# The additions of the dilated rotations on the vector engine instead of GpSimd, the keys' scaling in a step of its own

### Which function is being tuned?

```python
def apply_rope(x, cos, sin):
    half = x.shape[-1] // 2
    xf = x.astype(jnp.float32)
    x1, x2 = xf[..., :half], xf[..., half:]
    c, s = cos[:, :, None, :], sin[:, :, None, :]
    return jnp.concatenate([x1 * c - x2 * s, x2 * c + x1 * s], axis=-1).astype(x.dtype)

def dilated_branch(qkv, cos, sin, q_norm_g, k_norm_g):
    B, S, _ = qkv.shape
    n_heads = DIL_GROUPS * DIL_HEADS_PER_GROUP
    q, k, v = (t.reshape(B, S, n_heads, DIL_HEAD_DIM) for t in jnp.split(qkv, 3, axis=-1))
    q = apply_rope(rms_norm(q, q_norm_g), cos, sin)
    k = apply_rope(rms_norm(k, k_norm_g), cos, sin)
    ...
```

### Which lines change?

Each vector step `d_rope` now also does the two additions, behind its products and after waiting for them. GpSimd's `d_rope` is gone; a new step `d_scale`, once per group, scales the keys. It waits for the key step of the vector engine and for GpSimd's own inverse root. The transposes of the queries and ScalarE's copies into `stg` now wait for the vector engine's step, the transposes of the keys for `d_scale`.

```diff
--- before.py
+++ after.py
@@ -152,7 +152,7 @@
     for g in range(GROUPS):
         b = 20 + 6 * g
         put(b, ("d_rs", g, 0), ("d_rope", g, 0))
-        put(b + 2, ("tr", "dq", 2 * g), ("tr", "dq", 2 * g + 1), ("d_rs", g, 1), ("d_rope", g, 1))
+        put(b + 2, ("tr", "dq", 2 * g), ("tr", "dq", 2 * g + 1), ("d_rs", g, 1), ("d_rope", g, 1), ("d_scale", g))
         put(b + 4, ("tr", "dk", 2 * g), ("tr", "dk", 2 * g + 1))
         put(b + 5, *scores(g, 0))
         put(b + 6, *scores(g, 1))
@@ -765,8 +765,8 @@
                     pe.wait_ge(*{
                              "mqn": lambda: after("vector", ("q_rope", t), layer), "mqp": lambda: after("gpsimd", ("q_rope", t), layer),
                              "mkn": lambda: after("vector", ("k_norm",), layer),
-                             "dq": lambda: after("gpsimd", ("d_rope", i // 2, 0), layer),
-                             "dk": lambda: after("gpsimd", ("d_rope", i // 2, 1), layer)}[what]())
+                             "dq": lambda: after("vector", ("d_rope", i // 2, 0), layer),
+                             "dk": lambda: after("gpsimd", ("d_scale", i // 2), layer)}[what]())
                 src = {"q": lambda h: hd(qn, t, h), "qg": lambda h: hd(qg, t, h), "k": lambda h: hd(kn, t, h),
                        "mqn": lambda h: mq[:, t, h * QK:h * QK + HD], "mqp": lambda h: mq[:, t, (h + 1) * QK - P:(h + 1) * QK],
                        "mkn": lambda h: kv[:, t, h * 2 * HD:h * 2 * HD + HD],
@@ -1026,7 +1026,7 @@
 
                         act.wait_ge(*full(("tr", "mkp", 0), layer))
                     else:
-                        act.wait_ge(*after("gpsimd", ("d_rope", (i - 1) // 3, 0) if i % 3 == 1 else ("d_rope", i // 3 - 1, 1), layer))
+                        act.wait_ge(*after("vector", ("d_rope", (i - 1) // 3, 0) if i % 3 == 1 else ("d_rope", i // 3 - 1, 1), layer))
                 elif what == "z" and i != A:
                     act.wait_ge(*full(("yT", {C: A, B: C}[i], 1), layer))
                 elif what == "gate":
@@ -1563,7 +1563,11 @@
                 s4 = stg.rearrange("p t (h d) -> p t h d", h=H)
                 g4 = gate.rearrange("p t (h d) -> p t h d", h=H)
                 tt(g4, s4, rg[name][0].unsqueeze(2).broadcast_to([P, NT, H, HD]), ALU.mult)
-                tt(s4, s4, rg[name][1].unsqueeze(2).broadcast_to([P, NT, H, HD]), ALU.mult).then_inc(part("vector", step), 1)
+                own_next(tt(s4, s4, rg[name][1].unsqueeze(2).broadcast_to([P, NT, H, HD]), ALU.mult), layer)
+                n = HD // 2
+                x, v = (b.rearrange("p t (h d) -> p (t h) d", h=H) for b in (gate, stg))
+                tt(x[:, :, 0:n], x[:, :, 0:n], v[:, :, n:HD], ALU.add)
+                tt(x[:, :, n:HD], x[:, :, n:HD], v[:, :, 0:n], ALU.add).then_inc(part("vector", step), 1)
 
             n3 = nmx.rearrange("p a t h -> p a (t h)")[:, 1:, :]
             d3 = den.rearrange("p a t h -> p a (t h)")[:, 1:, :]
@@ -1813,7 +1817,7 @@
                 pool.wait_ge(*block_taken(unit_of("dil", i), layer))
                 if g > 0:
 
-                    pool.wait_ge(*(after("gpsimd", ("d_rope", g - 1, 1), layer) if k else after("scalar", ("soft", max(g - 2, 0), 1), layer)))
+                    pool.wait_ge(*(after("gpsimd", ("d_scale", g - 1), layer) if k else after("scalar", ("soft", max(g - 2, 0), 1), layer)))
                 ss, r = d_part[d_slot(i)], d_root[d_slot(i)]
                 if k == 0:
                     own_next(tc(r, ss, "eps_hd", ALU.add), layer)
@@ -1822,19 +1826,11 @@
                     last = inverse_root(r, ss, 1.0 / HD, layer)
                 last.then_inc(part("gpsimd", step), 1)
 
-            def d_rope(step, layer):
-                _, g, k = step
-                pool.wait_ge(*after("vector", step, layer))
-                n = HD // 2
-                x = gate.rearrange("p t (h d) -> p (t h) d", h=H)
-                v = stg.rearrange("p t (h d) -> p (t h) d", h=H)
-                tt(x[:, :, 0:n], x[:, :, 0:n], v[:, :, n:HD], ALU.add)
-                last = tt(x[:, :, n:HD], x[:, :, n:HD], v[:, :, 0:n], ALU.add)
-                if k == 1:
-
-                    own_next(last, layer)
-                    for t in range(NT):
-                        last = tt(heads(gate[:, t, :]), heads(gate[:, t, :]), per_head(d_root[2][:, t, :]), ALU.mult)
+            def d_scale(step, layer):
+                pool.wait_ge(*after("gpsimd", ("d_rs", step[1], 1), layer))
+                pool.wait_ge(*after("vector", ("d_rope", step[1], 1), layer))
+                for t in range(NT):
+                    last = tt(heads(gate[:, t, :]), heads(gate[:, t, :]), per_head(d_root[2][:, t, :]), ALU.mult)
                 last.then_inc(part("gpsimd", step), 1)
 
             def d_out(step, layer):
@@ -1846,7 +1842,7 @@
             parts = {"evict_branch": evict, "norm": norm, "m_tables": m_tables, "d_tables": d_tables, "lat_norm": lat_norm, "kpe": kpe,
                      "q_rs": q_rs, "q_rope": q_rope, "k_rs": k_rs, "dn_gc": dn_gc,
                      "dn_ss": dn_ss, "dn_M": dn_M,
-                     "dn_dec": dn_dec, "dn_o": dn_o, "dn_on": dn_on, "d_rs": d_rs, "d_rope": d_rope, "d_out": d_out}
+                     "dn_dec": dn_dec, "dn_o": dn_o, "dn_on": dn_on, "d_rs": d_rs, "d_scale": d_scale, "d_out": d_out}
             for s in (*bank_free, *bank_full):
                 pool.sem_inc(s, OPEN)
             nc.gpsimd.memset(heads(qgT[:, 0, :])[:, :, 0:CH], 0.0).then_inc(start["zeros"], 1)
```

### What does the profiler show before the change?

One profiled execution on the slowest core, in us unless ns is written; L12 is line 12 of the kernel. 1 busy time (PEld: TensorE's weight loads), 2 busy tenths in 40 slices (PEclk: granted clock), 3 DMA queues, 4 the chain that ended last, 5 costly groups with the idle time before them and its releaser, 6 DMA issues.

```text
span 847.9 us, 13534 instructions
## 1 busy us (share of the span) xinstructions
PE 820.5 (97%) x5260; PEld 692.0 (82%) x5260; DVE 563.4 (66%) x730; ACT 487.6 (58%) x1070; POOL 222.2 (26%) x207
## 2 busy tenths in 40 slices
PE   7998999999999999999999899998999999999998
PEld 6986888778888888888888778877888888888886
DVE  5467868947576467485655868598674755866753
ACT  5777575638466555344458773846664846444541
POOL 0052103424434002241103520045070330116020
PEclk9999999999999999999999999999999999999999
DMA  8564535344424435356455463445353443364651
GB/s 230 183 193 154 174 102 149 113 137 150 127 80 146 141 106 178 120 182 215 137 171 165 138 196 103 150 129 170 100 150 101 149 131 97 122 198 141 189 192 50
DMA packets 69974, 124.21 MB, mean 146 GB/s; under 512 B 7197, under 2 KB 14487, under 8 KB 69911
## 3 DMA queue, kind: packets, MB, share of 16 engines
q1 hardware_dynamic: 69488, 123.29, 47.0%
q10 hardware_dynamic: 423, 0.06, 0.0%
HBM read 122.29 MB, written 1.05 MB: 145 GB/s over the span
## 4 chain that ended last, share of the span: by engine, by line
PE 79%; DVE 7%; ACT 5%; POOL 4%; DMA 2%; issue 1%; POOLq 0%; ACTq 0%; SPq 0%; DVEq 0%
PE bank L688 20%; PE bank L690 20%; PE bank L689 20%; PE bank L820 3%; PE bank L792 2%; PE bank L774 2%; PE bank L882 2%; DVE w_lo L1286 1%; PE bank L893 1%; DVE at L1496 1%; PE bank L718 1%; PE bank L801 1%; DVE dn L1395 1%; ACT w_hi L1008 1%; DMA raw<-in_w_in 1%
## 5 line engine op out<-in xcount | busy, mean ns | idle before, releaser
L1286 DVE TENSOR_TENSOR w_lo<-raw,w_hi 128x1024 fp32r<-128x1024 f32 (+4 forms) x240 | 299.9, 1284 | 119.3 <-ACT w_hi L1008 117.5
L688 PE MATMUL bank<-w_hi,hT 128*128 128x512 f32 (+2 forms) x800 | 317.1, 396 | 3.5 <-ACT at L1078 2.5
L690 PE MATMUL bank<-w_hi,hT 128*128 128x512 f32 (+2 forms) x800 | 309.4, 387 | 0.0
L689 PE MATMUL bank<-w_lo,hT 128*128 128x512 f32 (+2 forms) x800 | 308.8, 386 | 0.0
L1008 ACT ACTIVATE w_hi<-raw 128x1024 fp32r<-128x1024 f32 (+4 forms) x240 | 234.5, 1017 | 62.7 <-PE bank L690 56.6
L688 PEld LDWEIGHTS bank<-w_hi,hT 128*128 128x128 f32 x800 | 151.2, 189 | 32.5 <-ACT at L1078 3.0
L690 PEld LDWEIGHTS bank<-w_hi,hT 128*128 128x128 f32 x800 | 151.1, 189 | 29.9
L689 PEld LDWEIGHTS bank<-w_lo,hT 128*128 128x128 f32 x800 | 151.3, 189 | 26.6
L1675 POOL TENSOR_TENSOR sm<-sm,tab 128x8 f32<-128x8 f32 (+2 forms) x44 | 49.3, 1120 | 205.8 <-ACT dn L1190 87.7
L1239 ACT ACTIVATE at<-at,sm 128x128 f32<-128x128 f32 (+1 forms) x64 | 32.8, 514 | 65.3 <-DVE sm L1531 50.8
L688 PE MATMUL bank<-w_hi,yT 128*128 128x512 f32 (+1 forms) x136 | 54.0, 397 | 6.9 <-DVE w_lo L1286 5.5
(11 more groups left out here) (202 smaller groups left out, 979.4 us busy)
## 6 DMA issues: line engine op xcount, KB each, us to landing
raw<-in_w_in SPq DMA_DIRECT2D x168, 512.0 KB, 4.3
raw<-in_w_branch SPq DMA_DIRECT2D x24, 512.0 KB, 4.5
raw<-in_w_out SPq DMA_DIRECT2D x16, 512.0 KB, 4.3
raw<-in_w_in SPq DMA_DIRECT2D x8, 384.0 KB, 4.4
raw<-in_w_in SPq DMA_DIRECT2D x8, 320.0 KB, 4.2
raw<-in_mla_w_kv_b SPq DMA_DIRECT2D x8, 256.0 KB, 2.8
raw<-in_mla_w_q_b SPq DMA_DIRECT2D x4, 384.0 KB, 3.5
xs<-in_x SPq DMA_DIRECT2D x2, 512.0 KB, 5.0
```

The costliest lines, as they stand in the source:

```text
L688: mm(o, src[0][:, a, tok], hi[:, k, :], start=starts and p == k == 0, stop=False)
L689: mm(o, src[0][:, a, tok], lo[:, k, :], start=False, stop=False)
L690: last = mm(o, src[1][:, a, tok], hi[:, k, :], start=False, stop=ends(u, p) and k == k1 - k0 - 1)
L1286: tt(view(w_lo, q % SPLIT, k1 - k0, n), view(raw, q % RAW, k1 - k0, n), view(w_hi, q % SPLIT, k1 - k0, n).bitcast(F32), ALU.subtract).then ...
```

### How fast was the old version?

| | before |
|---|---|
| time, median of 3 runs | 846.99 us (846.86 to 851.86) |
| span of the profiled execution | 847.9 us, 13534 instructions |
| TensorE busy | 820.5 us (97%) |
| vector engine busy | 563.4 us (66%) |
| ScalarE busy | 487.6 us (58%) |
| GpSimd busy | 222.2 us (26%) |
| mean granted TensorE clock | 0.992 of full |
| chain that ended last | PE 79%, DVE 7%, ACT 5%, POOL 4% |

### What was expected?

TensorE, busy 97% of the span, was taken to bound the kernel. Net waits of (1.96 - 1.0) x 2, about 1.9 us, plus about half of 1 us for the clock, gave 844.6 us, range 841.5 to 848.5.

### What happened to the run time?

The kernel needs nearly the same time, 0.35% less.

| | before | after |
|---|---|---|
| time, median of 20 runs each | 849.13 us | 845.89 us (844.67 to 847.98) |
| ratio after to before | | 0.9965, 95% interval 0.9955 to 0.9976 |
| span of the profiled execution | 847.9 us | 844.4 us |
| TensorE busy | 820.5 us | 818.8 us |
| vector engine busy | 563.4 us | 568.8 us |

The change gains 0.35%, about 3.0 us (2.0 to 3.8). The three runs known ahead of the prediction had a median of 846.99 us; 20 runs of the same kernel gave 849.13 us, so the difference is taken from the ratio.

What follows compares the result with a forecast made beforehand.

Steps and rivals of the forecast that it cites:

- one wait in group 0: Group 0, once per layer: TensorE's 1.96 us wait for the scaled keys goes, 3.9 us in two times.
- the two additions: Vector engine: about 1.22 us for two of 512 columns; 1.2 to 1.4 us added in each of 12 steps.
- the pair of weight splits behind them: Group 0, vector engine: 3.46 us beside GpSimd's additions, 2.35 us without; about 1.1 us back, only behind the first split.
- the added waits: Group 0: TensorE waits for weight splits coming later, with little slack on the first; about 1.0 us added per layer.
- the halved clock would give about half of 1 us: Behind the idle stretch, first layer only, clock 0.50 for some 2.5 us; about 1 us if gone, about half counted.
- The strongest way to the other side: Splits 1.3 us late in both places per layer, 5.2 less 3.9 us; halved clock stays or comes twice: about 849.5 us.

### Why was the prediction right, and which of its terms were off?

The main cause of the measured gain of 0.35% (849.13 to 845.89 us) is TensorE's wait for the scaled keys of group 0 (the first of the three groups of heads), 1.96 us in each layer, which the change removes together with the halved clock that followed it in some layers. With the scaling left out and the additions still on GpSimd, the kernel took 843.37 us against 850.0 us: the waits of 3.9 us and the clock behind them were worth 6.3 us. The change gains only about half of that, since its additions stand ahead of weight splits that TensorE then waits for. With the additions moved in groups 1 and 2 alone, where TensorE did not wait for them, the time was 849.95 us.

- That TensorE bounds the kernel and that the change acts through one wait in group 0: right. The row of the scaled keys, 3.9 us, is gone from the profile after, and the transposes wait for nothing.
- That the two additions cost the vector engine about 1.22 us: right, 1.21 us. That the pair of weight splits behind them, no longer slowed by GpSimd's additions, gets about 1.1 us back, but only behind its first split: right. The pair took 3.46 us, its first split 1.22 us and its second 2.32 us, against 2.35 us for the pair after the change. For the keys this relief hardly came, 3.20 us for the pair against 3.45 us, since the scaling now runs beside it. The Trainium skill, in its page "SBUF — State Buffer", section "Who interferes with whom", says that a vector instruction with two inputs in SBUF contends with a GpSimd instruction that reads SBUF. The trace agrees: the same pair took 3.46 us beside GpSimd's additions and 2.35 us without.
- That the added waits come to about 1.0 us per layer: mis-sized. They came to 1.22 us where there had been none and 0.25 us more at the second split, 1.47 us. So the waits alone gave 2 x (1.96 - 1.47), about 1.0 us, and not 1.9 us. TensorE had no slack on the first split, where the prediction allowed for a little: it cost all of the 1.21 us of the additions. The cause is the order on the vector engine, and not its load: with the same additions behind the next weight split instead of ahead of it, those waits were gone and the kernel took 843.58 us, 6.4 us below the kernel before and about 3 us below the change.
- That the halved clock would give about half of 1 us: mis-sized the other way. One halved stretch costs 1.6 us and not 1 us: the kernel before took 259.90 us for the same stretch of work with it, in its first layer, and 258.28 us without, in its second, with equal waits. It was also read from one profile, in which only the first layer showed it; with the additions moved in groups 1 and 2 alone, group 0 had nearly the same waits and both layers showed it. Over the runs taken side by side the mean granted clock rose from 0.9913 (15 runs) to 0.9936 (10 runs), about 1.9 us of 850. Partly by luck, the two errors nearly cancel: 2.4 us were forecast, about 3.0 us measured.
- The time of 844.6 us stood on 846.99 us, the median of three runs, and 20 runs of that kernel gave 849.13 us. So the time came out 1.3 us above the forecast although the gain was larger than forecast.
- The strongest way to the other side, both splits 1.3 us late in each layer and the halved clock staying: the first split was late by 1.22 us, as feared, but at the second TensorE itself came later, so only 0.25 us was added, and behind neither wait was the clock halved.

The clock is the part that a sum of waits misses. With the keys' additions alone moved, the waits fell by 1.3 us in sum, but what stayed was one piece of 1.78 us with the clock at 0.50 behind it in both layers (1.2 instead of 2.4 GHz), and the time moved by -0.6 us (-1.8 to +0.7). That interval also holds the 1.3 us, but the profile is finer: from the wait ahead of group 0 to one some 260 us on the kernel took 259.2 us in each layer, between the 259.9 and 258.3 us of the kernel before. With the queries' additions alone moved, the waits rose by 0.9 us in sum, in pieces of 1.22 and 1.70 us with a full clock behind each in the profile, and the time did not rise (-0.8 us, -1.7 to +0.1). The Trainium skill, in its page "TensorE: Matmul & The Clock Gate", section "HAM oscillation — how this bites in real kernels", describes DMA waits of about 3 to 5 us after which the next matmuls start at the low clock. The traces here show the same behind shorter waits, of 1.78 to 1.97 us.

What stays open: how often the halved clock followed the wait in the executions that were not profiled. Only the mean clock of each is on record, and it also holds halved stretches far from group 0, near 70 and 487 us, which lasted from about 3 to about 7 us in different profiles. It is uncertain too, by about 1 us of time (an estimate from the spread of 0.990 to 0.996 over the ten runs of the change). So the division of the 2.9 us into 1.0 us of waits and 1.9 us of clock is an account and not a separate measurement. Why one wait is followed by a halved clock and another of nearly the same length is not, no run here tells: 1.96 us in the second layer of the kernel before was not, 1.97 us with groups 1 and 2 alone changed was.

### What carries over to other kernels?

When work moves to an engine that feeds the bottleneck, place it in that engine's order behind the next operand that the bottleneck needs: the same additions cost 1.47 us per layer ahead of the weight split and nothing behind it. Judge a wait of TensorE by its length in one piece as well as by the sum, and look at the granted clock in the stretch behind it, in more than one run. Work taken off an engine where nobody waits for it, here two thirds of the additions, buys nothing.

### What did the hardware show that was not expected?

Behind single waits of 1.78 to 1.97 us in group 0 TensorE's granted clock stood at 0.50 for about 3 us in five of the six layers profiled with such a wait. Matmuls of 512 columns that follow each other at 0.23 us came at 0.43 us there, and the layer took about 1.6 us longer (259.90 against 258.28 us for the same stretch with the same waits). So removed waits of 3.9 us brought 6.3 us. Behind group 0's waits of 0.50, 0.75, 1.22 and 1.70 us no profile showed it. The change, which has pieces of 1.22 and 0.75 us in place of 1.96 and 0.50 us, gained 2.9 us in the runs side by side, where its waits fell by 1.0 us.
